# 104 instead of 96 tokens by gathered expert rows, in a two-block kernel with a PEER layer

## What was changed

The gathered tokens become 104 and the dense ones 152. The first six groups stay as they are; a seventh has 8 tokens and gives each head two partitions of 8 experts each, so that it needs 8 gathers per table and not 16. Its heads are summed with a second selection matrix (`SELH`), its indices and gates come in by a second small transfer, and its tokens by one more spread. The value gathers are paced over 30 dense pieces.

```diff
-ROW_TOKENS = 96
+ROW_TOKENS = 104
 TD = T - ROW_TOKENS
 GTOK = P // PH
-RGROUPS = ROW_TOKENS // GTOK
-ROWS = RGROUPS * TOPK
+HTOK = GTOK // 2
+FULL = ROW_TOKENS // GTOK
+RGROUPS = FULL + 1
+FULL_TOKENS, FULL_ROWS = FULL * GTOK, FULL * TOPK
+ROWS = FULL_ROWS + TOPK // 2
...
+def group_rows(g):
+
+    return range(g * TOPK, min((g + 1) * TOPK, ROWS))
+
+
+def values_before(m):
+
+    n = m - ROWS - VALUE_LEAD
+    return 0 if n < 0 else n * (XQ - 2) // (ROWS - VALUE_LEAD) + 1
...
-                        last = mm(psum[4 + m // 2][:, c:c + GTOK], YP[g % 4][:, m * P:(m + 1) * P], SELG,
+                        one = SELG if g < FULL else SELH
+                        last = mm(psum[4 + m // 2][:, c:c + one.shape[1]], YP[g % 4][:, m * P:(m + 1) * P], one,
                                   False, g == RGROUPS - 1)
...
-                due = [(g + 1) * XQ // RGROUPS + 2 for g in range(RGROUPS - 1)]
+                due = [values_before(ROWS + group_rows(g)[-1]) + 3 for g in range(RGROUPS - 1)]
...
                 def move_in(n, dst, name):
 
-                    pool.wait_ge(s(name), layer * 32 + 16)
+                    pool.wait_ge(s(name), layer * 48 + 16)
                     pool.sem_inc(tick, 1)
-                    pool.dma_start(dst.rearrange("p (g k) -> p g k", k=TOPK),
-                                   bounce[n].rearrange("(g t) (h k) -> (t h) g k", t=GTOK, k=TOPK)
+                    pool.dma_start(dst[:, 0:FULL_ROWS].rearrange("p (g k) -> p g k", k=TOPK),
+                                   bounce[n][0:FULL_TOKENS].rearrange("(g t) (h k) -> (t h) g k", t=GTOK, k=TOPK)
                                    ).then_inc(s(name), 16)
+                    pool.dma_start(dst[:, FULL_ROWS:ROWS],
+                                   bounce[n][FULL_TOKENS:ROW_TOKENS].rearrange("t (j k) -> (t j) k", k=TOPK // 2)
+                                   ).then_inc(s(name), 16)
 
                 def spread_rows(g):
 
-                    pool.dma_start(XNG[:, g % 2, :], bc(row_tokens[g * GTOK:(g + 1) * GTOK, :].unsqueeze(1),
-                                                        GTOK, PH, D)).then_inc(s("rows_moved"), 16)
+                    n = GTOK if g < FULL else HTOK
+                    pool.dma_start(XNG[:, g % 2, :], bc(row_tokens[g * GTOK:g * GTOK + n, :].unsqueeze(1),
+                                                        n, P // n, D)).then_inc(s("rows_moved"), 16)
...
-                        if m >= ROWS + VALUE_LEAD:
-                            pool.wait_ge(s("v_used"), since("v_used") + (m - ROWS - VALUE_LEAD) // (ROWS // XQ) + 1)
+                        if values_before(m):
+                            pool.wait_ge(s("v_used"), since("v_used") + values_before(m))
```

More of the change, by code:

```diff
@@ L72 @@
 GBATCHES = TD // BATCH
-ARENA = 46204
+ARENA = 46160
 MAIN = WSLOTS * WSIZE + 4096
@@ L202, in build @@
         SELG = const(GTOK)
+        SELH = const(HTOK)
         PAIR = const(2)
@@ L1313, in row_activations @@
                     act.wait_ge(s("row_summed"), since("row_summed") + POOL_ROWS)
-                    act.wait_ge(s("rows_used"), since("rows_used") + (g + 1) * TOPK - POOL_ROWS)
-                    own = ACTV[:, g * TOPK:(g + 1) * TOPK]
+                    act.wait_ge(s("rows_used"), since("rows_used") + group_rows(g)[-1] + 1 - POOL_ROWS)
+                    own = ACTV[:, group_rows(g)[0]:group_rows(g)[-1] + 1]
                     act.activation(own, own, ACT.Gelu_apprx_tanh).then_inc(s("row_acts"), 1)
@@ L1369, in _ @@
                         gate_onehots(1)
-                        act.wait_ge(s("gate_moved"), layer * 32 + 16)
+                        act.wait_ge(s("gate_moved"), layer * 48 + 16)
                     for n in range(gated_before(m), gated_before(m + 1)):
@@ L2106, in row_sums @@
                         dve.wait_ge(s("rows_used"), since("rows_used") + m + 1 - POOL_ROWS)
-                        if n % TOPK == TOPK - 1:
+                        if n == group_rows(g)[-1]:
                             dve.sem_inc(s("yp_ready"), 1)
@@ L2146, in _ @@
                 row_dots(dots, ROWS - dots)
-                dve.wait_ge(s("gate_moved"), layer * 32 + 32)
+                dve.wait_ge(s("gate_moved"), layer * 48 + 48)
                 for g in range(RGROUPS):
-                    own = slice(g * TOPK, (g + 1) * TOPK)
+                    own = slice(group_rows(g)[0], group_rows(g)[-1] + 1)
                     dve.wait_ge(s("row_acts"), since("row_acts") + g + 1)
                     steps(dve.tensor_tensor(ACTV[:, own], ACTV[:, own], GG[:, own], ALU.mult))
-                    row_sums(g * TOPK, TOPK)
+                    row_sums(g * TOPK, len(group_rows(g)))
                 for g in range(4):
@@ L2219, in _ @@
                 move_in(0, EG, "idx_moved")
-                pool.wait_ge(s("idx_moved"), layer * 32 + 32)
+                pool.wait_ge(s("idx_moved"), layer * 48 + 48)
                 pool.sem_inc(tick, 1)
@@ L2341, in _constants @@
     selg = (i[:, None] // PH == np.arange(GTOK)[None, :]).astype(f)
+    selh = (i[:, None] // (P // HTOK) == np.arange(HTOK)[None, :]).astype(f)
     pos = t.astype(np.float64)
@@ L2348, in _constants @@
     consts = np.concatenate([np.eye(P), np.ones((P, P)), -np.ones((P, P)), le, lt, nge, erow.reshape(P, -1),
-                             *rope, iota, selg, pair, zt], axis=1).astype(f)
+                             *rope, iota, selg, selh, pair, zt], axis=1).astype(f)
     deltas = np.linspace(math.log(1e-2) / 1.5, math.log(1e-2) / 0.3, HY)
```

## The computation

```python
def peer_ffn(xn, wq, sub_keys, u_tab, v_tab):
    ...
    idx = jnp.take_along_axis(cand_i, best_p, axis=-1)      # (256, 8, 16)
    gate = jax.nn.softmax(best_s, axis=-1)
    def expert_block(args):
        xb, ib, gb = args
        act = jnp.einsum('td,thkd->thk', xb.astype(jnp.float32), u_tab[ib].astype(jnp.float32))
        wgt = jax.nn.gelu(act) * gb
        return jnp.einsum('thk,thkd->td', wgt, v_tab[ib].astype(jnp.float32))
```

## Where the time went without the edit

| what | before |
|---|---|
| time, median of 3 | 2219.76 us (2216.51 to 2224.4) |
| span of the profiled execution | 2235.6 us |
| TensorE busy | 2158.1 us (97%) |
| VectorE busy | 1224.9 us (55%) |
| GpSimd busy | 542.2 us (24%) |
| moved by DMA | 616.29 MB, mean 276 GB/s |
| of that by the queue of the gathers | 208.82 MB |
| chain that ended last | TensorE 89%, DMA 6%, VectorE 2% |

### Its profile

One profiled execution on the slowest core, in us unless ns is written; L12 is line 12 of the kernel. 1 busy time (PEld: TensorE's weight loads), 2 busy tenths in 40 slices (PEclk: granted clock), 3 DMA queues, 4 the chain that ended last, 5 costly groups with the idle time before them and its releaser, 6 DMA issues.

```text
span 2235.6 us, 32160 instructions
## 1 busy us (share of the span) xinstructions
PE 2158.1 (97%) x13352; PEld 1933.9 (87%) x13352; DVE 1224.9 (55%) x2459; ACT 457.4 (20%) x1071; POOL 542.2 (24%) x434
## 2 busy tenths in 40 slices
PE   7998799999999999989999999999999989999998
PEld 3475488888678999989999999678999989999998
DVE  3245621112662997778744444661997779744443
ACT  3014310000251224433100000251224434100000
POOL 0000000000000065444434441000065545443331
PEclk9999899999999999999999999999999999999999
DMA  9136223434333599999999997433489999999996
GB/s 362 74 108 254 82 93 133 151 134 169 148 113 132 181 350 365 392 359 397 410 406 398 408 407 303 151 113 132 153 349 373 396 344 401 409 409 408 408 407 244
DMA packets 113515, 616.29 MB, mean 276 GB/s; under 512 B 10201, under 2 KB 10585, under 8 KB 95322
## 3 DMA queue, kind: packets, MB, share of 16 engines
q1 hardware_dynamic: 55578, 403.31, 46.2%
q0 software_dynamic: 57504, 208.82, 24.6%
q10 hardware_dynamic: 288, 2.10, 0.3%
HBM read 612.16 MB, written 2.03 MB: 275 GB/s over the span
## 4 chain that ended last, share of the span: by engine, by line
PE 89%; DMA 6%; DVE 2%; issue 1%; ACT 1%; POOL 0%; DVEq 0%; ACTq 0%
PE psum L424 87%; DMA arena<-in_peer_u,small 4%; PE psum L476 1%; DMA arena<-in_peer_v 1%; PE psum L524 1%; DMA arena<-in_w_mod 0%; DVE arena L1602 0%; POOL arena L2205 0%; DVE arena L2065 0%; DVE arena L2056 0%; ACT HT L1165 0%; DVE arena L1601 0%; DVE XT L2157 0%; DVE arena L2080 0%; ACT arena L1336 0%
## 5 line engine op out<-in xcount | busy, mean ns | idle before, releaser
L424 PE MATMUL psum<-arena 128*128 128x160 f32 (+5 forms) x6362 | 977.5, 316 | 21.2 <-ACT arena L1336 16.3
L424 PEld LDWEIGHTS psum<-arena 128*128 128x128 f32 (+1 forms) x6362 | 903.8, 191 | 78.9 <-issue 29.8
L424 PE MATMUL psum<-HT,arena 128*128 128x160 f32 (+1 forms) x5472 | 880.6, 321 | 12.7 <-ACT HT L1165 5.7
L424 PEld LDWEIGHTS psum<-HT,arena 128*128 128x128 f32 x5472 | 827.7, 192 | 51.7 <-issue 15.1
L2105 DVE SCALAR_TENSOR_TENSOR arena<-arena,small 128x1024 f32<-128x1024 f32 x180 | 231.3, 1285 | 300.7 <-DMA arena<-in_peer_v,small 291.5
L2205 POOL DMA_INDIRECT arena<-in_peer_v,small x192 | 227.5, 1185 | 354.6 <-PE psum L424 225.3
L2205 POOL DMA_INDIRECT arena<-in_peer_u,small x192 | 242.2, 1262 | 256.5 <-DVE small L2056 197.0
L2211 POOL DMA_DIRECT2D row_tokens<-arena x2 | 1.3, 626 | 1004.6 <-ACT arena L1037 1004.6
L2056 DVE CUSTOM_DVE_ANT_0 arena<-arena 128x1024 f32<-128x1024 f32 x168 | 200.0, 1222 | 39.5 <-DMA arena<-in_peer_u,small 38.7
L424 PE MATMUL psum<-arena,HT 128*128 128x384 f32 (+3 forms) x544 | 196.1, 518 | 0.5 <-ACT HT L1087 0.4
L424 PEld LDWEIGHTS psum<-arena,HT 128*128 128x128 f32 x544 | 104.6, 194 | 82.4 <-issue 35.3
(11 more groups left out here) (244 smaller groups left out, 1104.8 us busy)
## 6 DMA issues: line engine op xcount, KB each, us to landing
arena<-in_peer_ut SPq DMA_DIRECT2D x64, 2048.0 KB
arena<-in_peer_v SPq DMA_DIRECT2D x64, 2048.0 KB
arena<-in_w_mod SPq DMA_DIRECT2D x12, 2048.0 KB
arena<-in_w_in SPq DMA_DIRECT2D x16, 1536.0 KB
arena<-in_w_up SPq DMA_DIRECT2D x11, 2048.0 KB
arena<-in_peer_wq SPq DMA_DIRECT2D x8, 2048.0 KB
arena<-in_w_out SPq DMA_DIRECT2D x6, 2048.0 KB
arena<-in_w_down SPq DMA_DIRECT2D x11, 1024.0 KB
```

Source lines behind the costliest of these rows:

```text
L424: return pe.matmul(o, a, b, start=start, stop=stop, skip_group_check=True)
```

## Expected

The prediction took the full DMA engines to bound the expert stage: 44 us of added transfers - 13 slack - 4 earlier start = 27 us at most, less a little for present waits, +23 us: 2243 us, range 2222 to 2258.

## Timing with the edit

The edit cost 1.8% of the run time.

| what | before | after |
|---|---|---|
| time, median of 4 | 2221.68 us (2216.51 to 2224.4) | 2261.03 us (2260.25 to 2265.24) |
| ratio | 1 | 1.0179 (95% interval 1.0148 to 1.0211) |
| span of the profiled execution | 2235.6 us; 2227.0 us in a second profile | 2258.5 us |
| TensorE busy | 2158.1 us (97%) | 2124.3 us (94%) |
| moved by DMA | 616.29 MB | 634.23 MB |

The kernel is 39 us slower. The first profiled execution of before lies 14 us over the median of its times, so the profiles show a smaller difference than the times do.

A forecast was written before the change was run, and what follows sets the result against it.

The forecast's parts named there:

- The engine that bounds the stage: Expert stage of both layers: TensorE and DMA engines both full, 408 GB/s a real limit, so added transfers move the end later.
- TensorE's saving: Expert matmuls, both layers: 8 of 160 columns less in 8192 records, 6.7 ns each, 55 us, turning into waits.
- The added transfers: Expert stage: 17 times 0.52 MB or 8.9 MB more per layer, at 408 GB/s 21.8 us per layer, 44 us in both.
- The slack at the end of a layer: Transfers end some 8 and 13 us before TensorE; about 4 us needed behind the last leaves 4 + 9 us to absorb.
- the 4 us for an earlier start: Before the gathers begin, a faster TensorE consumes weights a little earlier, some 2 us per layer; 4 us in the sum.
- a little for TensorE's present waits: Last deduction, for waits TensorE already has: from 27 us slower at most to the forecast +23 us.
- The sum: Whole kernel: 44 - 13 - 4 = 27 us slower at most, less a little for present waits, forecast as +23 us.
- The strongest way to the other side: Expert stage: 408 GB/s is TensorE's demand; most of 55 us kept, kernel ends near 2185 us; chance of faster 0.11.

## Afterwards

### Why the prediction was right in its cause and too low in its size

The main cause of the 39 us: the expert stage of both layers is a stretch in which the DMA engines are full, at 408 GB/s before and 409 after, and the change adds 17.9 MB to it. The time that the packets of the two large queues took (their share of 16 engines' span, times the span) is 1622 us in the profile after and 1579 to 1583 us in the two of before, some 40 us more, as the kernel does. Three runs show that it is these transfers:

- With only the narrower matmuls and none of the added gathers the kernel took 2210.9 us.
- With every seventh gather of the changed kernel cut to 16 of 128 partitions, and every instruction of the engines kept, packet time fell by 40 us and the kernel by 34 us, to 2227.3 us.
- With the rows of its gathers cut to 896 of 1024 elements, and order, waits, pacing and number of gathers kept, the changed kernel took 2211.9 us in place of 2261.0. The products and sums of the rows were shorter by an eighth in this run too, so it alone would not show it.

Point by point:

- The engine that bounds the stage. The prediction took TensorE and the DMA engines as both full and the DMA engines as the ones that would hold the end. Right: after the change they move 409 GB/s, and TensorE waits 40.4 us for value weights where it waited 2.1 us.
- TensorE's saving, 55 us by 8 of 160 columns less in 8192 matmul records, of which nearly all was to turn into waits. The narrower records come at 127 to 128 ns where nothing holds them (436 in 56 us), as forecast, and they are worth little in time: the kernel before with its matmuls on 152 columns and nothing added took 2210.9 us, 9.1 us less than before (5 to 12 by the interval). Widening the score matmuls of the changed kernel to 160 columns again, 27 us of work, cost 8.4 us.
- The added transfers, set at 44 us. On the same 152 columns the changed kernel is 50 us slower than the one without the added group (2261.0 against 2210.9 us; 48 us by the ratios), and its packet time is 47 us longer. The term was small by a few us, which the intervals of the two ratios do not set apart from noise.
- The slack at the end of a layer, set at 13 us in both layers: "the last rows and weights still need about 4 us behind the last transfer". This is the step that failed. In layer one TensorE ended 4.2 us after the last transfer, as said. In layer two the last piece of weights landed at 2236.0 us, where the DMA engines ran out (share 0.03 from there on), and TensorE had its 64 matmuls (8.55 us) and the row sums still to do, 10.7 us in all. So 2 us of the 13 us of slack in that layer were absorbed and not 9. With the 4 us for an earlier start the prediction credited 17 us to the slack and the faster TensorE; measured alone, in the kernel before on 152 columns, they gave 9.1 us.
- The last step, "a little for TensorE's present waits", 4 us, was taken off with no row behind it, and those waits grew: TensorE's waits for ScalarE's part of the gates went from 16.3 and 10.8 us in the two profiles of before to 26.4 us. ScalarE waits for VectorE there (246.9 us in all after), and VectorE's waits for gathers of u went from 38.7 and 35.9 to 95.6 us. How much of the 39 us this makes is not shown: in the changed kernel with wider score matmuls the same waits of TensorE were 11.4 us.
- The sum. Three terms were off on the same side: 6 us on the transfers, 8 us on the slack and the faster TensorE, 4 us on the present waits. That turns the forecast of +23 us into 41 us (50 - 9), beside 39 measured. This agreement is no test of the account, as the two measured terms are the differences of the changed kernel and of the kernel before to one and the same run. The range, up to 2258 us, ended 3 us too low.
- The strongest way to the other side, that 408 GB/s is a demand and not a limit. It fell: with TensorE stalled and both queues waiting, the rate was 409 GB/s.

The Trainium skill, in "DMA: Bandwidth & Descriptors", section "Issuing engines are not separate DMA queues", says that transfers started by different engines run on the same 16 DMA engines and interleave. The trace agrees: weights of the values loaded by SyncE landed after 20.0 us (median) with the added gathers of GpSimd and, on the same 152 columns, after 18.5 us without them.

Of the change's other parts, the pacing is not the cause: with the value gathers paced three to a piece as before the kernel took 2261.1 us. TensorE also calls for the sums of a group of gathered rows one piece of weights sooner after its last gather than before, and waited 11.7 us for them; no run puts that back by itself, but the DMA engines moved 409 GB/s through such a wait (from 1140 to 1180 us). Its granted clock, 0.979 in the mean after and 0.982 to 0.990 in executions of before, fell in short stretches behind its waits (0.91 in the same 40 us), with the DMA engines as full as elsewhere. Some 10 of the 50 us that the added group costs are not explained by transfer time (with the short rows the kernel moves 8 MB less than the one without the group and is 1 us slower), and this stays open.

### What to carry to other kernels

When two engines are both full in a stage, work moved from one to the other can be paid in full by the receiver and hardly earned by the giver (here some 50 us paid, and 9 us earned of 55): price the receiver's bytes at the rate of the full stretch, and credit the giver only with the gap between their ends. Look at both ends of the stage for that gap, and count what has to run behind the last transfer if that is a load of weights: a whole piece of matmuls (10.7 us here), not the short tail (4.2 us). And a test that takes bytes away should take them from the full stretch, evenly and in transfers of the same shape: bytes taken from the end (the last 8 gathers of each table, down to 16 partitions) brought 2 us, and bytes taken evenly in small gathers brought less than their share.

### What was not expected of the hardware

Gathers into 16 partitions used transfer time out of proportion. With 15 of 104 gathers made small the rate was 395 GB/s at a DMA share of 1.02, where it is 409 with full gathers; 27.5 MB less moved took only 40 us off the packet time of the changed kernel, while 26.2 MB less in rows of 3584 bytes on all partitions took 58 us off. The Trainium skill, in "SBUF — State Buffer", section "Door 1: The DMA port swizzle", says that the rate depends on how many of the 16 ports the partitions reach; by its formula partitions 0 to 15 reach four. The direction agrees with the trace, but no run here varied the ports by themselves.

One load of weights can take 20 us to land although the rate does not fall: TensorE feels the time to landing, 20.0 us in place of 16.7, at 409 GB/s as at 408. At TensorE's own pace three slots hide about 16 us (an estimate: three times 8.1 us, less the 8.55 us of use).
